# The second tile's first group of matmuls in two halves of 256 tokens, and the first weights requested at the beginning

### What does this kernel compute?

```python
def even_layer(h, w_in, conv_w, pool_w, pool_scale, w_out):
    proj = h @ w_in                                   # 1024 -> 3072
    xa, gb, gc, za, xp, zp = jnp.split(proj, ...)     # each 512 wide
    ya = short_gated_conv(xa, gb, gc, conv_w) * jax.nn.silu(za)      # group A
    yb = multiscale_pool(xp, pool_w, pool_scale) * jax.nn.silu(zp)   # group B
    return jnp.concatenate([ya, yb], axis=-1) @ w_out
...
for i in range(DEPTH):
    h = rmsnorm(x, pre_norm[i])
    m = even_layer(...) if i % 2 == 0 else odd_layer(...)
    x = x + rmsnorm(m, post_norm[i])
```

### What does the change do?

Tile 0: the first pair of weights is requested ahead of everything else that GpSimd does for the rows, the fourth request (w0 3) comes right behind the second, "pre" of the second block goes ahead of "sq" of the third, `first_half(0)` goes ahead of the transpose of the third block in place of the fourth, four warming matmuls between the first two transposes are left out, and a small reciprocal on VectorE moves three blocks on. Tile 1: its first group A is done in two halves too, the first pair of chunks ahead of the transpose of its last block and the second pair behind it; the last blocks' norm steps stand behind "B" 2 of tile 0; group B 3 of tile 0 stands ahead of the last two transposes, and its VectorE part comes behind them (before, that was so for B 2). SyncE requests the first rows of tile 1 when the weights w0 6 have landed (before: w0 7) and its last rows when w0 10 has landed (before: w0 9).

```diff
--- before.py
+++ after.py
@@ -37,9 +37,9 @@
 
 
     st = [("ldp", 0, 0), ("ldp", 0, 1), ("ldp", 0, 2), ("ldp", 0, 3), ("ldp", -1, 0),
-          ("sq", 0, 0), ("var", 0, 0), ("w0", 0, 0), ("sq", 0, 1), ("var", 0, 1), ("w0", 0, 1), ("pre", 0, 0), ("sq", 0, 2), ("var", 0, 2),
-          ("pre", 0, 1), ("tr", 0, 0), ("sq", 0, 3), ("var", 0, 3), ("tr", 0, 1), ("pre", 0, 2),
-          ("pre", 0, 3), ("tr", 0, 2), ("tr", 0, 3), ("w0", 0, 3), ("w0", 0, 4),
+          ("w0", 0, 0), ("sq", 0, 0), ("var", 0, 0), ("sq", 0, 1), ("var", 0, 1), ("w0", 0, 1), ("w0", 0, 3), ("pre", 0, 0), ("pre", 0, 1),
+          ("sq", 0, 2), ("var", 0, 2), ("tr", 0, 0), ("sq", 0, 3), ("var", 0, 3), ("tr", 0, 1), ("pre", 0, 2),
+          ("pre", 0, 3), ("tr", 0, 2), ("tr", 0, 3), ("w0", 0, 4),
           ("sq", -1, 0), ("var", -1, 0), ("pre", -1, 0), ("wx", 0, 0), ("plw", 0, 0), ("w0", 0, 2), ("wx", 0, 1), ("w0", 0, 6), ("w0", 0, 7),
           ("w0", 0, 5), ("wx", 0, 2), ("w0", 0, 9), ("w0", 0, 10)]
     for k in range(NB):
@@ -78,9 +78,9 @@
             st += [("B", -1, 0), ("B", 0, 0), ("ldp", 1, 2), ("ldp", 1, 3), ("fold", 0, 1)]
             st += [("A", 0, 2), ("A", -1, 2), ("sq", 1, 0), ("var", 1, 0), ("conv", 0, 2), ("B", -1, 1), ("B", 0, 1)]
             st += [("sq", 1, 1), ("var", 1, 1), ("fold", 0, 2), ("pre", 1, 0), ("pre", 1, 1)]
-            st += [("A", 0, 3), ("sq", 1, 2), ("var", 1, 2), ("A", -1, 3), ("tr", 1, 0), ("tr", 1, 1), ("B", -1, 2)]
-            st += [("sq", 1, 3), ("var", 1, 3), ("pre", 1, 2), ("fold", 0, 3), ("pre", 1, 3), ("conv", 0, 3), ("B", 0, 2), ("tr", 1, 2)]
-            st += [("tr", 1, 3), ("late", 0, 2), ("B", -1, 3), ("B", 0, 3)]
+            st += [("A", 0, 3), ("A", -1, 3), ("tr", 1, 0), ("tr", 1, 1), ("B", -1, 2), ("fold", 0, 3), ("conv", 0, 3)]
+            st += [("B", 0, 2), ("sq", 1, 2), ("var", 1, 2), ("B", -1, 3), ("sq", 1, 3), ("var", 1, 3), ("pre", 1, 2)]
+            st += [("pre", 1, 3), ("B", 0, 3), ("tr", 1, 2), ("tr", 1, 3), ("late", 0, 3)]
         elif k == 1:
 
             st += head
@@ -354,9 +354,9 @@
                         e.wait_ge(*stored["st", k - NT, u])
 
                     if s == ("ldp", 1, 0):
-                        e.wait_ge(s_w0[7], 16)
+                        e.wait_ge(s_w0[6], 16)
                     if s == ("ldp", 1, 2):
-                        e.wait_ge(s_w0[9], 16)
+                        e.wait_ge(s_w0[10], 16)
                     if parts_of(s) == 1:
                         e.dma_start(out=row(kind, k, u)[0:rows, :], in_=src).then_inc(loaded(kind, k, u)[0], 16)
                     else:
@@ -444,14 +444,14 @@
                     i = e.matmul(out=dst, lhsT=Win[:, slot, dk, :], rhs=rhs[:, dk, :], start=(dk == 0), stop=(dk == 7))
                 return i
 
-            def first_half(pair):
-
-                e.wait_ge(d_hT, nHT["tr", 0, 1])
+            def first_half(k, pair):
+
+                e.wait_ge(d_hT, nHT["tr", k, 1])
                 e.wait_ge(s_w0[pair], 16)
                 for i in (2 * pair, 2 * pair + 1):
                     part = parts["A"][i]
-                    bank_free(("A", 0, 0), part)
-                    chunk(i, bank(("A", 0, 0), part)[:, 0:256], hT[0][:, :, 0:256])
+                    bank_free(("A", k, 0), part)
+                    chunk(i, bank(("A", k, 0), part)[:, 0:256], hT[k][:, :, 0:256])
 
             def rows_ready(k, dk):
 
@@ -472,9 +472,9 @@
                 kind, k, j = s
                 if kind == "tr" and k < NPE:
                     if k == 0:
-                        warm((14, 4, 4, 0)[j])
-                    if k == 0 and j == 3:
-                        first_half(0)
+                        warm((14, 0, 4, 0)[j])
+                    if s in (("tr", 0, 2), ("tr", 1, 3)):
+                        first_half(k, 0)
                     if k == 0 and j == 0:
                         e.wait_ge(s_ident, 1)
                     rows = HAL if k < 0 else 128
@@ -490,7 +490,7 @@
                     i.then_inc(p_tr, 1)
                     if k == 0 and j == 3:
                         warm(4)
-                        first_half(1)
+                        first_half(0, 1)
                 elif kind in ("A", "B") and k < 0:
                     e.wait_ge(d_hT, nHT["tr", -1, 0])
                     if kind == "A":
@@ -503,10 +503,12 @@
                         e.wait_ge(a_fold, 2 * j + 2)
                         chunk(6 * j + 4, bank(s, "xp")[:, 0:HAL], hTh).then_inc(p_ch, 1)
                 elif kind in ("A", "B"):
-                    if s == ("A", 0, 0):
+                    if s == ("A", 1, 0):
+                        first_half(1, 1)
+                    if kind == "A" and k < NPE and j == 0:
                         for i, part in enumerate(parts["A"]):
-                            chunk(i, bank(s, part)[:, 256:512], hT[0][:, :, 256:512],
-                                  0 if i == 0 else None).then_inc(p_ch, 1)
+                            chunk(i, bank(s, part)[:, 256:512], hT[k][:, :, 256:512],
+                                  k if i == 0 else None).then_inc(p_ch, 1)
                         continue
                     for i, part in enumerate(parts[kind]):
                         if k == 0 and i % 2 == 0:
@@ -705,7 +707,7 @@
             for s in ORDER:
                 kind, k, j = s
                 l = layer_of(k)
-                if s == ("B", 0, 2):
+                if s == ("B", 0, 3):
                     continue
                 if kind == "late":
                     kind, s = "B", ("B", k, j)
@@ -721,8 +723,7 @@
                     e.tensor_scalar(out=xi.rearrange("p (c a i) -> p a c i", c=8, a=4)[0:rows, 2:4],
                                     in0=row("ldp", k, j).rearrange("p (a c i) -> p a c i", a=4, c=8)[0:rows, 2:4],
                                     scalar1=c_r(k, j, j + 1)[0:rows, :], scalar2=None, op0=ALU.mult).then_inc(d_xs, 1)
-                    if s == ("pre", 0, 0):
-                        e.wait_ge(s_cst, 16)
+                    if s == ("pre", 0, 3):
                         e.wait_ge(s_zero, 1)
                         e.reciprocal(out=small[:, 282:346], in_=cst[:, 48:112]).then_inc(s_rcnt, 1)
                 elif kind == "tr" and k >= NPE:
@@ -742,6 +743,8 @@
                     rows = HAL if k < 0 else 128
                     dst = hTh[:, :, :] if k < 0 else hT[par(k)][:, :, j * 128:j * 128 + rows]
                     e.wait_ge(p_tr, nTr[s])
+                    if s == ("tr", 0, 0):
+                        e.wait_ge(s_cst, 16)
                     src = bank(s, "t").bitcast(BF16)
                     if s == ("tr", 0, 3):
                         for c in (0, 4):
```

### What did one profiled run look like?

The page is one execution under the profiler, slowest core; times in us unless marked ns, Lnnn a source line. Parts: engine busy times, 40 slices in busy tenths (PEclk is TensorE's granted clock), DMA queues, the critical chain, the costliest instruction groups (busy, mean ns, idle before and its releaser), DMA issues.

```text
span 938.2 us, 16037 instructions; the slowest of 8 cores (936.7 to 938.2 us)
## 1 busy us (share of the span) xinstructions
PE 918.3 (98%) x4579; PEld 436.4 (47%) x4670; DVE 588.3 (63%) x992; ACT 426.5 (45%) x1103; POOL 430.5 (46%) x376
## 2 busy tenths in 40 slices
PE   7999999999999999999999999999999999999997
PEld 4554444444444444444444444444444444444443
DVE  3575787968778786886845455463545644555435
ACT  4263554363463535445264354544545355353312
POOL 6333435553443454435546463543535535355342
PEclk9999999999999999999999999999999999999999
DMA  8998353395244143425969434144243333431142
GB/s 174 184 199 226 112 147 129 100 166 180 68 154 116 69 135 112 158 68 120 228 157 191 137 113 135 70 134 112 97 129 111 119 86 119 108 136 45 57 147 112
DMA packets 61878, 120.98 MB, mean 129 GB/s; under 512 B 6608, under 2 KB 35536, under 8 KB 61792
## 3 DMA queue, kind: packets, MB, share of 16 engines
q1 hardware_dynamic: 52880, 103.04, 35.9%
q0 software_dynamic: 8912, 16.91, 12.2%
HBM read 103.28 MB, written 33.55 MB: 146 GB/s over the span
## 4 chain that ended last, share of the span: by engine, by line
PE 93%; DVE 2%; issue 2%; DMA 1%; ACT 1%; POOL 0%; DVEq 0%; POOLq 0%; ACTq 0%
PE psG L444 56%; PE psO L588 21%; PE psG L545 12%; PE psG L558 2%; PE psG L588 1%; DMA Win<-win 1%; DVE tmpw L799 1%; ACT xs L624 1%; DMA ring<-x 1%; POOL small L956 0%; PE psG L522 0%; DVE hT L733 0%; ACT tmpo L699 0%; PE psG L567 0%; PE psG L488 0%
## 5 line engine op out<-in xcount | busy, mean ns | idle before, releaser
L444 PE MATMUL psG<-hT,Win 128*128 128x512 bf16 (+1 forms) x2533 | 564.9, 376 | 4.4 <-DMA Win<-win 0.9
L444 PEld LDWEIGHTS psG<-hT,Win 128*128 128x128 bf16 x2592 | 250.6, 98 | 284.9 <-issue 3.8
L992 POOL TENSOR_TENSOR ring<-ring,tmpo 128x1024 f32<-128x1024 f32 x60 | 147.9, 2465 | 83.7 <-DVE tmpo L921 83.6
L699 ACT ACTIVATE tmpo<-psO 128x1024 f32<-128x1024 f32 x60 | 61.3, 1021 | 123.1 <-PE psO L588 123.0
L588 PE MATMUL psO<-Wout,yT 128*128 128x512 bf16 x504 | 115.1, 379 | 0.4
L986 POOL TENSOR_TENSOR small<-small 128x1 f32<-128x1 f32 x64 | 42.8, 668 | 156.9 <-DVE small L897 154.0
L545 PE MATMUL psG<-Wv,hT 128*128 128x512 bf16 x504 | 112.5, 379 | 0.6 <-DVE tmpa L852 0.2
L624 ACT ACTIVATE xs<-ring,small 128x256 bf16<-128x256 f32 x224 | 93.5, 498 | 26.1 <-POOL small L956 26.1
L588 PE MATMUL psO<-Win,yT 128*128 128x512 bf16 x450 | 103.8, 379 | 0.7
L672 ACT ACTIVATE vbuf<-psG,small 128x512 bf16<-128x512 f32 x64 | 46.3, 773 | 119.3 <-DVE small L837 119.3
L981 POOL TENSOR_TENSOR yT<-tmpa,tmps 128x512 bf16<-128x512 f32 x64 | 80.6, 1270 | 32.8 <-DVE tmps L843 32.4
(11 more groups left out here) (87 smaller groups left out, 780.7 us busy)
## 6 DMA issues: line engine op xcount, KB each, us to landing
ring<-x SPq DMA_DIRECT2D x72, 512.0 KB, 5.9
ring<-x SPq DMA_DIRECT2D x224, 128.0 KB, 3.9
x<-ring SPq DMA_DIRECT2D x32, 512.0 KB, 3.1
out<-ring SPq DMA_DIRECT2D x31, 512.0 KB, 2.8
Win<-win POOLq DMA_DIRECT2D x8, 512.0 KB, 14.0
Win<-winz POOLq DMA_DIRECT2D x8, 512.0 KB, 14.5
Wout<-wout POOLq DMA_DIRECT2D x4, 512.0 KB, 24.3
Wv<-winv POOLq DMA_DIRECT2D x4, 512.0 KB, 16.0
```

Of the source, the lines that this page charges most:

```text
L444: i = e.matmul(out=dst, lhsT=Win[:, slot, dk, :], rhs=rhs[:, dk, :], start=(dk == 0), stop=(dk == 7))
L699: e.activation(out=tmpo[nOut[s] % 2][:, :], in_=pso(k, j), func=AF.Square, scale=RD, accum_out=c_pss(k, j)).then_inc(a_po, 1)
L992: e.tensor_tensor(out=x_in[:, :], in0=x_in[:, :], in1=tmpo[n % 2][:, :], op=ALU.add).then_inc(g_add, 1)
```

### What were the times without the change?

| | |
|---|---|
| time, median of 3 | 940.74 us (939.75 to 941.66) |
| the profiled execution's own time | 939.73 us |
| its span, slowest core | 938.2 us (cores 936.7 to 938.2) |
| PE busy | 918.3 us, 98% of the span |
| DVE, ACT, POOL busy | 588.3, 426.5, 430.5 us |
| chain that ended last | PE 93%, DVE 2%, issue 2%, DMA 1%, ACT 1% |
| granted clock, by core | 0.996 to 0.999 |

### Did it help?

About level: a run takes 0.15% more time than it did.

The changed kernel takes 941.80 us (median of 20 runs) against 940.15 us for the kernel before, timed beside it. The ratio is 1.0015, with a 95% interval from 1.0009 to 1.0022: it is slower by about 1.4 us, where 1.7 us less was forecast. 941.80 us also lies above the range of 937.3 to 941.2 us.

A forecast was written before the change was run, and what follows sets the result against it. The prediction took TensorE, busy for 98% of the span, as the bound, leaving only its idle time at two places. Gains of 1.0 + 0.7 = 1.7 us from 940.74 gave 939.0 us, range 937.3 to 941.2 us.

The forecast's parts named there:

- Requesting the weights 5 us sooner lets the first half begin 2 to 3 us sooner: Tile 0's start: earlier weights, with the second block scaled before the third's squares, start the first half 2 to 3 us sooner.
- Those weights delay rows 2 and 3 by 2 to 3 us: Tile 0, 5 to 15 us: DMA engines are at 0.88 and 1.02, so early weights delay these rows 2 to 3 us.
- The clock is only 0.73 there and four warming matmuls go: Tile 0, around the second pair: low clock and less warming, named beside the 1 us gain without a size of its own.
- strongest way to the other side: Tile 0: early weights hold up rows, the last transpose comes 2 us later, low clock lasts longer; 942.2 us at the end.
- The second pair begins 1 us sooner: Tile 0: the second pair, behind the last transpose, begins about 1 us sooner, not 3; counted as 1.0 us.
- In tile 1 the wait of 1.08 us goes: Tile 1's last transpose: its 1.08 us wait goes with group B 3 and a first half ahead; tile 1's net gain 0.7 us.
- The short matmuls cost 0.4 us: Tile 1's halves: 64 matmuls of 256 tokens cost about 0.4 us more than 32 of 512.

The follow-up runs named there:

- tile 0's part alone: The changed kernel with tile 1's order, weight conditions and whole first group put back as before; ratio 1.0014 to the kernel before.
- tile 1's part: Run alone: the changed kernel with tile 0's order, requests, warming and small reciprocal put back as before; ratio 1.0003 to the kernel before.

### Why was the prediction wrong?

The main cause of the slower time is the clock at the start. Before TensorE can run the first 16 half matmuls (the first half: two chunks of weights on the tokens 0 to 255) it has little to do. In the changed kernel four warming matmuls are gone from that stretch, and behind it TensorE waits for its first weights with nothing to do on all eight cores, 1.2 to 3.6 us each, where before three cores waited, at most 0.9 us. The granted clock fell to 0.50 (1.2 GHz) on all eight cores, before that wait had begun on seven of them, and was low for 6.8 us as the mean of the cores; in the kernel before it fell on two cores and was low for 0.9 us as the mean. On four cores it was still low when the weights came, and on two it fell while the first half ran. The first half took 2.95 us as the mean instead of 1.91, and on two cores, the two slowest of the run, the next two chunks (the second pair) begin more than 2 us later than on any core before.

The number that shows it: with four warming matmuls put back between the first two transposes and four more added ahead of the first half, and nothing else moved, the slowest core went from 940.20 to 939.17 us and the ratio to the kernel before from 1.0015 to 1.0005. With the weights requested late as before the same warming took the slowest core from 940.27 to 939.33 us and the ratio from 1.0019 to 1.0003. The slowest core of the kernel before is at 938.8 us, so the warming gives back two thirds to three quarters of the loss. The intervals of the ratios overlap (0.9994 to 1.0015 with warming, 1.0009 to 1.0022 without); the slowest cores differ by 1.03 and 0.94 us, with standard errors of 0.2 and 0.4. Taking the four warming matmuls out of the kernel before, and nothing else, let the clock fall on all eight cores of its profile too, but for a shorter time (4.7 us as the mean), and left the second pair where it was (19.08 against 19.12 us). So the missing matmuls alone do not make the loss; in the changed kernel the longer wait comes on top. What the missing matmuls and the wait each cost was not separated further. This agrees with the Trainium skill, "TensorE: Matmul & The Clock Gate", Part 1, by which the array's default is the lower of two clocks and activity lifts it: in these traces the first half takes 1.91 us at the higher clock and 3.57 us at the lower, and more matmuls ahead of it bring it near the first (2.15 us as the mean).

Point by point:

- *Requesting the weights 5 us sooner lets the first half begin 2 to 3 us sooner.* This is the step that failed first. They were requested at 2.7 us instead of about 8, and the first half began at 15.41 us as the mean of the cores instead of 15.47. With the request alone put back to its old place it began at 15.35 us. Requested 5 us sooner, the weights took 12.6 us to land instead of 7.6, and landed at 15.3 us as the mean in both kernels: in the changed kernel the DMA engines are at 0.92 or more of their time from 5 us on, on every core. The prediction had read that load, and charged it to the rows of x alone; it let the weights themselves land sooner. There was also less to win than it took from the slowest core: before, five of the eight cores did not wait for these weights at all.
- *Those weights delay rows 2 and 3 by 2 to 3 us.* The mechanism was right, its size for the last block too: the fourth block's squares began 2.6 us later as the mean (14.43 against 11.84 us), the third's 1.1 us later (11.00 against 9.94 us). With the request put back, the fourth was at 11.80 us again. This alone did not cost what the kernel lost: with the rows in time and the warming as changed the ratio was 1.0019. With the warming in place it is worth 0.3 us (938.23 against 937.93 us, mean of all cores of all executions, standard error of the difference 0.1). The Trainium skill, "DMA: Bandwidth & Descriptors", section "Issuing engines are not separate DMA queues", says that requests of SyncE and GpSimd end on the same 16 engines and interleave; the trace agrees, as GpSimd's request, made sooner, held up the fourth block that SyncE had asked for by 2.6 us.
- *The clock is only 0.73 there and four warming matmuls go.* The prediction named this and gave it no price outside the sentence on the other side. This is the second step that failed, and the one that made most of the loss. It should have been a term of the sum: on a core at half the clock the first half costs 3.57 - 1.91 = 1.66 us more, and the transposes 1.91 us instead of 1.1 to 1.2. It should also have been weighed for the slowest of eight cores, since the clock differs from core to core and from run to run. The prediction's strongest way to the other side had both mechanisms (the last transpose 2 us later, the low clock longer) and gave 942.2 us. The last transpose ended at 19.68 us as the mean against 17.83, 1.85 us later, and 941.8 us was measured. So the mechanism was seen, but it was kept out of the sum and of the range, which ended at 941.2 us.
- *The second pair begins 1 us sooner.* It began 1.47 us later as the mean: 1.04 us for the slower first half and 0.43 us net for what lies around it. Transposes at the low clock and rows that come late are in that; they were not separated.
- *In tile 1 the wait of 1.08 us goes.* It moved. The last transpose no longer waits, but the one before it waits 1.2 us on every core, because in the new list order ScalarE comes to the squares of the third block only behind the activation of group B 2 of the first tile (at 62.74 us on one core), when the rows have already landed. The prediction looked at when the rows arrive and not at ScalarE's own order.
- *The short matmuls cost 0.4 us.* Nothing measured speaks against that size: with tile 0's part alone the stretch from the second pair to the end took 917.85 us, and with both parts 918.38 us, 0.53 us more, for the halves and the moved wait together. The kernel before took 918.26 us there with the same tile 1 as the first of these, so single executions differ by about as much, and the size itself was not measured. So tile 1's part, forecast at +0.7 us, is worth about nothing or a little less: alone it had the ratio 1.0003 (0.9991 to 1.0014). This is the third step that failed.

Three things stay open. The kernel with its weights requested late and more warming is as fast as the kernel before within its interval, but its cores are 0.4 us longer as the mean (937.93 against 937.51 us); tile 1's part accounts for 0.16 us of that, by its own run, and for the rest no cause was isolated. Why the weights land at the same time whether they are requested at 2.7 or at 7.5 us was not tried by itself. And the new order of tile 0, with the first half ahead of two transposes, and the earlier request of the fourth weights were never run alone; with the request of the first weights put back and the warming added the second pair begins at 19.33 us against 19.12, so they cost little on the mean of the cores.

### What carries over to other kernels?

Ahead of the first long run of matmuls, look for what TensorE does while it waits, core by core, and not only for how long: a stretch with little to do can halve the speed of what follows it, a wait behind it can keep it so, and a chain behind that in the same queue (here two transposes) pays too. Look for where the clock falls, and not only for where TensorE waits: here it fell before the wait on seven of eight cores. A request that is moved forward into a stretch in which the DMA engines are already full need not land sooner, and takes its time from what was in flight. When a step is moved in a shared program order, follow it on each engine: the wait that it is meant to remove may come back on the engine that now has something in front of it.

### What did the runs show of the hardware?

The mean clock of a core does not tell what the clock costs. In the kernel before with only four warming matmuls taken away, the mean clock over all cores and executions was 0.9953 (50 of 80 cores at 0.995 or less, 13 below it) and the time was 1.0004 of before; in the changed kernel it was no lower, 0.9958 (52 of 144, 39 below), and the time was 1.0015. In the profiles the low stretch ended before the first half on five cores in the first of these and on two in the other; that what counts is whether it falls on work that the rest waits for is a reading of these profiles, and no run tried it by itself.

Warming is not certain to hold the clock either. With twelve warming matmuls between the first transpose and the first half, two cores of eight with the weights requested early (2.54 and 3.22 us), and one of eight with them requested late (3.39 us), still ran the first half at the lower clock for at least a part.
